# Cached-key logits with the queries held still on four column parts of TensorE

## Chip, cores and metric

The kernel runs on one core of one Trainium2 chip, in one launch. The metric is the device time of the whole program in microseconds (us). Its engines are TensorE (PE; PEld is its loading of weights), the vector engine (DVE), ScalarE (ACT), GpSimd (POOL) and SyncE (SP), which issues the DMAs.

## What is computed

One layer of a decoder is applied to a prompt of 1024 tokens and to a sample group of 8 sequences of 4 new tokens (32 sample tokens). The change is in the attention of the sample group: each sample token has 12 heads in three groups of 4, and its logits run over the cached keys of its own sequence and over the new ones.

```python
# group g: dilation (1, 4, 16)[g], window (128, 512, 2048)[g]
idx = n_buf + arange(t)[:, None] - dil * arange(nk)[None, :]
logits = einsum('bthd,btkhd->bthk', q, k_all[:, idx]) * ATT_SCALE + bias.T
probs, lse = softmax_lse(where(valid, logits, NEG_INF))
o = einsum('bthk,btkhd->bthd', probs, v_all[:, idx])
# then the three groups' outputs of a head are mixed by softmax(lse)
```

The queries and keys are normalised first; the prompt has a banded attention of its own. Behind attention follow the output projection, a gated recurrent branch, a wide feed-forward block and a last gate.

## The kernel before

Every tensor has its features on the 128 partitions and its 1056 tokens (1024 prompt, 32 sample) along the free axis. The program is a prologue, the attention stage (`attention`, from L465), and the dense stages. Each engine has its own list of instructions, written out by the five functions `sync`, `gpsimd`, `scalar`, `vector` and `tensor`; semaphores tie them.

Attention goes through 12 steps, s = 3 × head + group. A step has nine beats, i = 0 to 8 (`walk`, L605). In beat i every engine does two things: its part of the projection of the *next* step's q, k or v (a third of the tokens of one of them: 24 passes, `project`, L1171) and its part of the attention of the *current* step (`cur`). For the current step TensorE turns v round in beats 0 to 2, computes the prompt's logits for pairs of 128-query blocks in beats 2 to 5 (`logits`, p = 0 to 3) and the samples' in beat 6 (p = 4), turns the probabilities round one beat after their logits (`transpose_probs`, L1249) and multiplies them with v another beat later (`values`, L1264). Between, the vector engine takes maxima and scales the probabilities (L988 to L994), and ScalarE takes exponentials.

The samples' cached keys are loaded by SyncE in four quarters (`load_cache`, L647) into two buffers of `kcache`, taken in turn. A quarter holds 2, 8 or 4 *cache slots* of 128 keys (groups 0, 1, 2), each with the 4, 1 or 2 queries that look at it (`CSLOT`, L45). `cached_logits` (L1233) handles quarter pc in beat pc + 2: for each slot the block of 128 × 128 keys is the stationary operand, and its queries are the moving columns. The result, keys × 32 queries, stands in the PSUM part `pLT`; ScalarE copies it to `lt_s` in beat 5 (L881 to L884), and TensorE transposes it beside the logits of the new keys in beat 6 (L1222 to L1225). The semaphore `kc_used` tells SyncE that a quarter has been read.

Other work shares these engines. The vector engine and GpSimd split each projection weight in a high and a low part (ScalarE the high, `w_hi`, L795; GpSimd the low, `w_lo`, L783). For groups 1 and 2 the vector engine multiplies the cached values itself, in beats 4 to 7 of the next step (`cached_values`, L1038); in group 1 of heads 1 to 3 it weighs and adds the previous head's outputs in beats 3 and 4 (`weigh`, `combine`, L1088 to L1108). A copy normalises the next step's q and k (L964); projection i needs what was normalised from the buffer that it overwrites (L1184).

Of the kernel before, what the change touches and what calls it, by code (L numbers as in the profile page):

```python
# [24 lines left out]
ACT = mybir.ActivationFunctionType  # L25
# [4 lines left out]
P = 128  # L30
# [173 lines left out]
def prologue(nc, ctx, a, shared):  # L204
# [40 lines left out]
    def sync(sp):  # L245
# [25 lines left out]
        sp.dma_start(shared["gqk"][:], a["g_qk"]).then_inc(S["once"], 16)  # L271
        sp.dma_start(shared["same_seq"][:], a["same_seq"]).then_inc(S["once"], 16)
        for g in range(NG):
            sp.wait_ge(S["bias_copied"], 2 * (g + 1))
            sp.dma_start(bias_dram[g], brow[:, g, :]).then_inc(S["bias_stored"], 16)
# [189 lines left out]
def attention(nc, ctx, a, shared):  # L465
# [31 lines left out]
    same_seq = alloc("same_seq", [NS, NS])  # L497
    lt_s = alloc("lt_s", [P, NS])
    L = alloc("L", [P, 2, 2, 2 * P])
# [23 lines left out]
    shared.update(att_hi=att_hi, att_lo=att_lo, lo_at=lo_at, hi_at=hi_at, o_at=o_at, e_at=e_at, gqk=gqk, same_seq=same_seq,  # L523
                  m_all=m_all, s_all=s_all, L=L)
    assert hi_at - lo_at >= 4 * HG * T

    S = shared["S"]
    for n in ("w0_loaded w1_loaded whi wlo bias_loaded kc0_loaded kc1_loaded vc_loaded k_stored v_stored lse_stored e_loaded "
              "att_stored att_loaded att_hi att_lo once init2 initp proj sq_done ssum ln_done rs_done normed ones_done sq_hi_done sq_lo_done v_out vt_psum vt_done ga_out "
              "s_psum newb max_done nmax_done exp_done rcp_done p_norm pt_psum pt_ready o_psum o_ready new_used lt_ready "  # L530
              "kc_used lns lse_done lse_psum lse_copied mix_loaded mix_max sub ex mix_sum rec mixed mix_stored prod comb_a "
              "comb").split():
        S[n] = sem("at_" + n)

    earlier = {"probs_stored": ("once", 32), "probs_loaded": ("wp_lo", PKD), "vals_prod": ("p_hi", PKD), "vals_sum": ("wp_hi", PKD),
               "vals_done": ("sq_x", KD)}
# [85 lines left out]
    pO, pX = (shared["pair"][:, c] for c in range(2))  # L622
    pLT, pSS, pLSE = pX[:, 0:NS], pX[0:NS, P:2 * P + NS], pX[0:NG * SLOTS, 384:512]

# [153 lines left out]
    def gpsimd(pool):  # L778

        def split_lo(b):  # L780
            pool.wait_ge(S["whi"], b + 1)
            nk = KD if b < NQ else HG
            pool.tensor_tensor(w_lo[:, b % 2, 0:nk], w_raw[:, b % 2, 0:nk], w_hi[:, b % 2, 0:nk].bitcast(F32), ALU.subtract).then_inc(S["wlo"], 1)  # L783

        def body(cur, nxt, i):
            if i % 3 == 0:
                split_lo(3 * nxt + i // 3 + 1)
        walk(body)

    def scalar(act):  # L790
# [67 lines left out]
        def body(cur, nxt, i):  # L858
# [16 lines left out]
            if cur is not None:  # L875
                j, g = divmod(cur, NG)
                if cur == NSTEP and i in (4, 5, 6):
                    split_head(i - 4)
                if core and 0 <= i - 2 < PAIRS:
                    exps(cur, i - 2)  # L880
                if core and i == 5:  # L881
                    act.wait_ge(S["kc_used"], 4 * (cur + 1))
                    wait(act, "s_psum", PAIRS * cur)
                    act.activation(lt_s[0:CK[g]], pLT[0:CK[g]], ACT.Copy).then_inc(S["lt_ready"], 1)  # L884
                if g == 0 and j and i == 0:
                    log_sums(j - 1)
                if g == 0 and j and i == 6:
                    weights(j - 1)
# [27 lines left out]
    def vector(dve):  # L916
# [242 lines left out]
        dve.wait_ge(S["initp"], 3)  # L1159
        wait(dve, "once", 16 * 2)  # L1160
        dve.tensor_scalar(gqk[:, 0:1], gqk[:, 0:1], SCALE, None, ALU.mult).then_inc(S["init2"], 1)
# [6 lines left out]
    def tensor(pe):  # L1168
# [48 lines left out]
        def logits(s, p):  # L1217
# [4 lines left out]
            if p == PAIRS - 1:  # L1222
                pe.wait_ge(S["lt_ready"], s + 1)
                pe.matmul(pSS[:, 0:NS], q[:, NP_:T], k[:, NP_:T], start=True, stop=True)
                ins = pe.transpose(pSS[:, NS:NS + CK[g]], lt_s[0:CK[g], :], ident[0:CK[g], 0:CK[g]])  # L1225
            else:
# [6 lines left out]
        def cached_logits(s, pc):  # L1233

            j, g = divmod(s, NG)
            pe.wait_ge(S[f"kc{pc % 2}_loaded"], 16 * (2 * s + pc // 2 + 1))
            if pc == 0:
                pe.wait_ge(S["normed"], 6 * (s + 1))
                wait(pe, "max_done", PAIRS * s)
                wait(pe, "lse_copied", j)  # L1240
            n = CSLOT[g] // 4
            w = 8 // n
            for c in range(n):
                at = 8 * pc + c * w
                ins = pe.matmul(pLT[0:CK[g], at:at + w], kc[:, pc % 2, c, 0:CK[g]], qkt[s % 2][:, 0, NP_ + at:NP_ + at + w],  # L1245
                                start=True, stop=True)
            ins.then_inc(S["kc_used"], 1)
# [53 lines left out]
        def body(cur, nxt, i):  # L1301
# [4 lines left out]
            if cur is not None:  # L1306
                j, g = divmod(cur, NG)
                if g == 0 and j and i == 1:
                    lse_transpose(j - 1)
                if core and 0 <= i - 2 < 4:  # L1310
                    cached_logits(cur, i - 2)
# [1301 lines left out]
def layout(i):  # L2613
# [6 lines left out]
    of = np.arange(NS) // DS  # L2620
    out["same_seq"] = np.where(of[:, None] == of[None, :], 0, NEG).astype(np.float32)
    w_in = i["w_in"][0]
    att = 3 * NG * HG * HD
# [53 lines left out]
```

## Time and profile before

| | |
|---|---|
| median of 3 runs | 2085.67 us (2081.07 to 2087.2) |
| profiled execution, first to last instruction | 2086.8 us |
| TensorE busy | 2035.7 us, 98% |
| weight loads busy | 2001.3 us, 96% |
| vector engine, ScalarE, GpSimd busy | 1178.7, 883.0, 778.5 us |
| chain that ended last | TensorE 82%, GpSimd 5%, vector engine 4% |

A busy TensorE counts passes that overlap, so 98% doesn't mean that it is at its peak. What a pass costs is read from the distance of its start to the next start. The chain follows back, from the last instruction, what each one waited for: its shares tell on whose time the end depends.

### The profile page before, as it was taken

How to read it: one execution, taken by the hardware profiler on the slowest of the kernel's cores; microseconds unless marked ns; L12 is line 12 of the kernel's file. 1: busy time of each engine (PE TensorE's matmuls, PEld its weight loads, DVE VectorE, ACT ScalarE, POOL GpSimd, SP SyncE). 2: the span in 40 equal slices, each digit the busy share in tenths (PEclk: the TensorE clock that was granted, in tenths of full speed). 3: DMA queues.
4: the chain of work that ended last, by engine and by line, in shares of the span. 5: the costliest groups of instructions: out<-in, count | busy, mean ns of one | idle time of the engine just before them, and what ended most of it. 6: DMA issues, size and time to landing. Idle time of an engine off the chain costs nothing.

```text
span 2086.8 us, 35359 instructions
## 1 busy us (share of the span) xinstructions
PE 2035.7 (98%) x14064; PEld 2001.3 (96%) x14064; DVE 1178.7 (56%) x1811; ACT 883.0 (42%) x1581; POOL 778.5 (37%) x594
## 2 busy tenths in 40 slices
PE   8999999999999999999999999999999899999998
PEld 6999999999999999999999999999999899999998
DVE  7433555555664532777712434767676667776654
ACT  6444444444433332666711234434344544444531
POOL 0111111111111122222222134555555799999830
PEclk9999999999999999999999999999999999999999
DMA  8124334344344422111111133243444654444132
GB/s 289 54 83 158 124 117 175 129 117 178 105 147 156 110 65 69 46 40 45 41 52 51 52 124 114 103 155 141 143 152 164 219 166 155 155 145 145 59 137 83
DMA packets 99670, 248.44 MB, mean 119 GB/s; under 512 B 22683, under 2 KB 35335, under 8 KB 97427
## 3 DMA queue, kind: packets, MB, share of 16 engines
q1 hardware_dynamic: 99508, 246.20, 35.7%
q8 instruction: 112, 1.84, 0.4%
q14 instruction: 50, 0.41, 0.1%
HBM read 193.65 MB, written 54.87 MB: 119 GB/s over the span
## 4 chain that ended last, share of the span: by engine, by line
PE 82%; POOL 5%; DVE 4%; issue 3%; ACT 3%; DMA 2%; SPq 0%; ACTq 0%; POOLq 0%; DVEq 0%
PE ps L1778 27%; PE ps L1832 25%; PE ps L1191 22%; POOL dn_lo L2226 3%; PE ps L1270 1%; PE ps L1245 1%; PE ps L1229 1%; DMA dn_raw<-w_ds 1%; PE ps L1261 1%; PE ps L1859 1%; PE ps L1202 1%; PE ps L1212 1%; PE ps L1203 0%; PE ps L1849 0%; POOL w_lo L2208 0%
## 5 line engine op out<-in xcount | busy, mean ns | idle before, releaser
L1191 PE MATMUL ps<-act_lo,w_hi 128*128 128x352 f32 x1056 | 352.3, 334 | 1.3 <-ACT pe_stage L312 1.3
L1191 PE MATMUL ps<-act_hi,w_lo 128*128 128x352 f32 x1056 | 341.5, 323 | 0.0
L1191 PE MATMUL ps<-act_hi,w_hi 128*128 128x352 f32 x1056 | 340.8, 323 | 0.0
L783 POOL TENSOR_TENSOR w_lo<-w_raw,w_hi 128x1024 fp32r<-128x1024 f32 (+1 forms) x44 | 107.2, 2437 | 608.3 <-ACT w_hi L795 608.3
L2208 POOL TENSOR_TENSOR w_lo<-w_raw,w_hi 128x1024 fp32r<-128x1024 f32 (+1 forms) x54 | 133.3, 2469 | 377.2 <-ACT w_hi L1894 377.2
L1191 PEld LDWEIGHTS ps<-act_lo,w_hi 128*128 128x128 f32 x1056 | 200.0, 189 | 2.6 <-ACT pe_stage L312 1.6
L1191 PEld LDWEIGHTS ps<-act_hi,w_hi 128*128 128x128 f32 x1056 | 200.5, 190 | 0.1
L1191 PEld LDWEIGHTS ps<-act_hi,w_lo 128*128 128x128 f32 x1056 | 199.6, 189 | 0.0
L1832 PE MATMUL ps<-op_lo,dn_hi 128*128 128x264 f32 x896 | 185.0, 288 | 14.8 <-POOL dn_lo L2226 8.1
L1832 PE MATMUL ps<-op_lo,up_hi 128*128 128x264 f32 x896 | 183.6, 286 | 4.9 <-issue 3.9
L2379 DVE TENSOR_TENSOR x_res<-x_res,ps 128x528 f32<-128x528 f32 x208 | 141.6, 699 | 75.9 <-PE ps L1832 74.7
L1832 PE MATMUL ps<-op_hi,dn_lo 128*128 128x264 f32 x896 | 183.0, 286 | 0.0
L1832 PE MATMUL ps<-op_hi,dn_hi 128*128 128x264 f32 x896 | 182.6, 285 | 0.0
L1832 PE MATMUL ps<-op_hi,up_lo 128*128 128x264 f32 x896 | 182.3, 285 | 0.0
L1832 PE MATMUL ps<-op_hi,up_hi 128*128 128x264 f32 x896 | 182.2, 285 | 0.0
L1778 PE MATMUL ps<-act_lo,w_hi 128*128 128x352 f32 x768 | 167.1, 326 | 3.5 <-POOL w_lo L2208 3.5
L1778 PE MATMUL ps<-act_hi,w_lo 128*128 128x352 f32 x768 | 166.0, 323 | 0.0
L1778 PE MATMUL ps<-act_hi,w_hi 128*128 128x352 f32 x768 | 165.7, 324 | 0.0
L2226 POOL TENSOR_TENSOR up_lo<-up_raw,up_hi 128x512 fp32r<-128x512 f32 x80 | 124.3, 1555 | 103.0 <-ACT up_hi L2014 103.0
L2226 POOL TENSOR_TENSOR dn_lo<-dn_raw,dn_hi 128x256 fp32r<-128x256 f32 x160 | 157.3, 1004 | 13.9 <-ACT dn_hi L2014 13.1
L1832 PEld LDWEIGHTS ps<-op_lo,dn_hi 128*128 128x128 f32 x896 | 139.8, 190 | 18.1 <-POOL dn_lo L2226 10.6
L1832 PEld LDWEIGHTS ps<-op_lo,up_hi 128*128 128x128 f32 x896 | 139.6, 190 | 5.4 <-issue 5.3
(319 smaller groups left out, 4404.3 us busy)
## 6 DMA issues: line engine op xcount, KB each, us to landing
hid_raw<-hid_dram SPq DMA_DIRECT2D x56, 528.0 KB, 4.0
w_raw<-w_qkv SPq DMA_DIRECT2D x36, 512.0 KB, 4.9
hid_dram<-hid_stage SPq DMA_DIRECT2D x16, 1056.0 KB, 5.0
probs_bc<-probs_dram SPq DMA_DIRECT2D x8, 2048.0 KB, 9.7
up_raw<-w_us SPq DMA_DIRECT2D x32, 512.0 KB, 6.5
dn_raw<-w_ds SPq DMA_DIRECT2D x64, 256.0 KB, 4.0
hid_dram<-hid_stage SPq DMA_DIRECT2D x16, 792.0 KB, 3.5
kcache<-kc SPq DMA_DIRECT2D x16, 512.0 KB, 4.2
```

Source lines behind the costliest of these rows:

```text
L783: pool.tensor_tensor(w_lo[:, b % 2, 0:nk], w_raw[:, b % 2, 0:nk], w_hi[:, b % 2, 0:nk].bitcast(F32), ALU.subtract).then_inc(S["wlo"], 1)
L1191: ins = pe.matmul(pj[c][:, 0:CH], w[:, b % 2, k], x[:, k, c * CH:(c + 1) * CH], start=k == 0 and x is act_lo, stop=k == KD - 1 and w is w_lo)
L1202: pe.matmul(pN[:, 0:CH], ones_r[:], sq_lo[:, n % 2], start=True, stop=False)
L1212: ins = pe.transpose(pPT[:, x * P:(x + 1) * P], vT[:, u * P:(u + 1) * P], ident[:])
L1229: ins = pe.matmul(pS[:, x * 256:x * 256 + nb * P], q[:, u * P:(u + 1) * P], k[:, first * P:(first + nb) * P], start=True, stop=True)
L1245: ins = pe.matmul(pLT[0:CK[g], at:at + w], kc[:, pc % 2, c, 0:CK[g]], qkt[s % 2][:, 0, NP_ + at:NP_ + at + w], start=True, stop=True)
L1261: ins = pe.transpose(pPT[:, at * P:(at + 1) * P], L[:, p % 2, x, b * P:(b + 1) * P], ident[:])
L1778: ins = pe.matmul(ps[s][:, c, 0:CH], w[:, k], at, start=k == 0 and x is lo, stop=k == nk - 1 and w is wlo)
L1832: ins = pe.matmul(out[:, q], w[:, k], x[:, at + k, q * QT:(q + 1) * QT], start=m in (1, 2, 7) and k == 0 and x is ol[o], stop=k == nk - 1 ...
L2208: pool.tensor_tensor(wlo[:, 0:nk], w_raw[:, s, 0:nk], whi[:, 0:nk].bitcast(F32), ALU.subtract).then_inc(S["wlo"], 1)
L2226: pool.tensor_tensor(lo, src, hi.bitcast(F32), ALU.subtract).then_inc(S["wlo_p"], 1)
L2379: dve.tensor_tensor(dst, dst, chain(r, m), ALU.add).then_inc(S[f"e{m}"], 1)
```

## The change

The operands change places. In `cached_logits` a slot's queries are now stationary, as a block of 8 columns of which only its own are not zero, and the 128 keys of the slot stream through. The output of a slot is 8 partitions × 128 keys. Slot n goes to column part n mod 4 of TensorE, that is to PSUM partitions 32 × (n mod 4) onward; the 2, 8 or 4 slots of one part are accumulated into the same 8 partitions, each slot's queries in rows of their own. The quarters are taken two at a time, 0 and 1 in beat 3, 2 and 3 in beat 5. GpSimd makes the blocks (`spread_queries`: it zeroes `q_spread` and copies the step's 32 query columns to their places). ScalarE copies the four strips of 8 partitions into `lt_s`, whose other partitions were zeroed once. Instead of the transpose a matmul with a constant 0/1 matrix `fold`, loaded in the prologue, gathers the 32 rows.

```diff
+        sp.dma_start(shared["fold"][:], a["fold"]).then_inc(S["once"], 16)
...
+    qd = alloc("q_spread", [P, 256])
+    fold = alloc("fold", [P, NG, NS])
-    lt_s = alloc("lt_s", [P, NS])
+    lt_s = alloc("lt_s", [P, P])
...
+    def spread_at(g, slot):
+        t, j = divmod(slot, 4)
+        at = QW * (rounds(g) * j + t)
+        return qd[:, at:at + QW]
...
+        def spread_queries(s):
+            g = s % NG
+            w, n = per_slot(g), rounds(g)
+            wait(pool, "kc_used", 4 * s)
+            pool.memset(qd[:], 0.0).then_inc(S["spread"], 1)
+            pool.wait_ge(S["spread"], 2 * s + 1)
+            pool.wait_ge(S["normed"], 6 * (s + 1))
+            q = qkt[s % 2][:, 0, NP_:T].rearrange("p (t j x) -> p t j x", t=n, j=4)
+            pool.tensor_copy(spread_places(g), q).then_inc(S["spread"], 1)
...
-                    act.activation(lt_s[0:CK[g]], pLT[0:CK[g]], ACT.Copy).then_inc(S["lt_ready"], 1)
+                    act.wait_ge(S["lt_zero"], 1)
+                    for c in range(4):
+                        own = slice(32 * c, 32 * c + QW)
+                        ins = act.activation(lt_s[own], pLT[own], ACT.Copy)
+                    ins.then_inc(S["lt_ready"], 1)
...
-                ins = pe.transpose(pSS[:, NS:NS + CK[g]], lt_s[0:CK[g], :], ident[0:CK[g], 0:CK[g]])
+                ins = pe.matmul(pSS[:, NS:NS + P], fold[:, g], lt_s[:], start=True, stop=True)
...
-            n = CSLOT[g] // 4
-            w = 8 // n
+                pe.wait_ge(S["spread"], 2 * (s + 1))
+            n = rounds(g)
             for c in range(n):
-                at = 8 * pc + c * w
-                ins = pe.matmul(pLT[0:CK[g], at:at + w], kc[:, pc % 2, c, 0:CK[g]], qkt[s % 2][:, 0, NP_ + at:NP_ + at + w],
-                                start=True, stop=True)
+                t, col = divmod(n * pc + c, 4)
+                ins = pe.matmul(pLT[32 * col:32 * col + QW], spread_at(g, n * pc + c), kc[:, pc % 2, c], start=t == 0,
+                                stop=t == n - 1, skip_group_check=True)
             ins.then_inc(S["kc_used"], 1)
...
-                if core and 0 <= i - 2 < 4:
+                if core and i in (3, 5):
+                    cached_logits(cur, i - 3)
                     cached_logits(cur, i - 2)
```

The order of TensorE's instructions shows the new places. In beats 3 and 4 of the first step of group 1 (names are output<-operands: `ps` is PSUM, `L` the probabilities, `pt` their transposes, act and w the projection's) these rows stood, the second piece a beat later than the first:

```order
642 L1191 MATMUL ps<-act_hi,w_lo 128x352
643 L1245 MATMUL ps<-qkt_72,kcache 128x1 x8
644 L1229 MATMUL ps<-qkt_72 128x128
645 L1229 MATMUL ps<-qkt_72 128x256
646 L1261 MATMUL ps<-ident,L 128x128 x3
```

```order
672 L1191 MATMUL ps<-act_hi,w_lo 128x352
673 L1245 MATMUL ps<-qkt_72,kcache 128x1 x8
674 L1229 MATMUL ps<-qkt_72 128x128
675 L1229 MATMUL ps<-qkt_72 128x256
676 L1261 MATMUL ps<-ident,L 128x128 x3
677 L1270 MATMUL ps<-pt,v_tok 128x128 x3
```

Of the change, the same two beats (its lines are numbered some 40 higher):

```order
639 L1231 MATMUL ps<-act_hi,w_lo 128x352
640 L1285 MATMUL ps<-kcache,q_spread 8x128 x16
641 L1269 MATMUL ps<-qkt_72 128x128
642 L1269 MATMUL ps<-qkt_72 128x256
643 L1301 MATMUL ps<-ident,L 128x128 x3
```

```order
669 L1231 MATMUL ps<-act_hi,w_lo 128x352
670 L1269 MATMUL ps<-qkt_72 128x128
671 L1269 MATMUL ps<-qkt_72 128x256
672 L1301 MATMUL ps<-ident,L 128x128 x3
673 L1310 MATMUL ps<-pt,v_tok 128x128 x3
```

Beat 3 has the 16 matmuls of two quarters in a row, and beat 4 none between its projection and its logits.

On ScalarE, in beat 5 of the same step, the copy into `lt_s` stands between the exponentials (L832, L868) and the copy of the transposed probabilities (L842, L878). Before:

```order
128 L832 ACTIVATE L,s_all<-L,nmax 128x128
129 L832 ACTIVATE L,s_all<-L,nmax 128x256
130 L884 ACTIVATE lt_s<-ps 128x32
131 L842 ACTIVATE pt<-ps 128x384
132 L801 ACTIVATE qk_sq<-ps 128x352
```

Of the change:

```order
128 L868 ACTIVATE L,s_all<-L,nmax 128x128
129 L868 ACTIVATE L,s_all<-L,nmax 128x256
130 L923 ACTIVATE lt_s<-ps 8x128 x4
131 L878 ACTIVATE pt<-ps 128x384
132 L837 ACTIVATE qk_sq<-ps 128x352
```

Nothing moved there; one instruction became four.

## Rows read from the trace of the kernel before

**Rows 1.** The page: the span, and the chain that ended last by engine.

```profile
span 2086.8 us, 35359 instructions
...
PE 82%; POOL 5%; DVE 4%; issue 3%; ACT 3%; DMA 2%; SPq 0%; ACTq 0%; POOLq 0%; DVEq 0%
```

**Rows 2.** TensorE's timeline, group 1 of head 1, beat 2: start, length, line, form, passes.

```profile
303.32 1.84 PE L1245 MATMUL ps<-qkt,kcache 128*128 128x1 f32 x16
305.03 0.90 PE L1229 MATMUL ps<-qkt 128*128 128x128 f32 x4
```

**Rows 3.** TensorE's timeline, group 0 of head 2, beat 5.

```profile
422.30 0.51 PE L1245 MATMUL ps<-qkt,kcache 128*128 128x4 f32 x4
422.66 1.11 PE L1229 MATMUL ps<-qkt 128*128 128x256 f32 x4
423.61 0.60 PE L1261 MATMUL ps<-ident,L 128*128 128x128 f32 x4
424.05 1.06 PE L1270 MATMUL ps<-pt,v_tok 128*128 128x128 f32 x8
```

**Rows 4.** TensorE's timeline, group 2 of head 1, beat 4.

```profile
367.80 0.95 PE L1245 MATMUL ps<-qkt,kcache 128*128 128x2 f32 x8
368.61 0.69 PE L1229 MATMUL ps<-qkt 128*128 128x128 f32 x4
```

**Rows 5.** TensorE's timeline, group 1 of head 1, beat 6.

```profile
332.74 0.32 PE L1191 MATMUL ps<-act_hi,w_hi 128*128 128x352 f32 x1
332.89 0.32 PE L1191 MATMUL ps<-act_hi,w_lo 128*128 128x352 f32 x1
333.14 0.25 PE L1224 MATMUL ps<-qkt 128*32 128x32 f32 x2
333.32 0.28 PE L1225 MATMUL ps<-ident,lt_s 128*32 128x128 f32 x1
333.44 0.49 PE L1261 MATMUL ps<-ident,L 128*128 128x128 f32 x3
```

**Rows 6.** TensorE's timeline, group 1 of head 1, beats 4 and 5.

```profile
319.02 0.90 PE L1229 MATMUL ps<-qkt 128*128 128x128 f32 x4
319.98 0.55 PE L1261 MATMUL ps<-ident,L 128*128 128x128 f32 x3
...
321.17 0.43 PE L1191 MATMUL ps<-act_lo,w_hi 128*128 128x352 f32 x1
```

**Rows 7.** The vector engine's timeline, group 1 of head 1, beats 3 and 4.

```profile
313.05 0.28 DVE L1023 CUSTOM_DVE_ANT_0 L<-ps,bias 128x128 f32<-128x128 f32 x1 [2.28 <-issue]
...
313.90 1.25 DVE L1094 TENSOR_TENSOR o<-o,e_bc 128x1056 f32<-128x1056 f32 x1
...
317.20 1.96 DVE L1107 TENSOR_TENSOR o<-o,o 128x1024 f32<-128x1024 f32 x1
...
319.37 0.55 DVE L993 TENSOR_SCALAR L<-L,rsum 128x128 f32<-128x128 f32 x2
...
320.27 0.84 DVE L964 SCALAR_TENSOR_TENSOR qkt<-ps,gqk,qk_rs 128x320 f32<-128x320 f32 x2
```

**Rows 8.** ScalarE's groups by form: count | busy us, mean ns | idle before.

```profile
L842 ACT ACTIVATE pt<-ps 128x512 f32<-128x512 f32 x12 | 6.9, 579 | 0.3 <-PE ps L1270 0.3
...
L884 ACT ACTIVATE lt_s<-ps 128x32 f32<-128x32 f32 x12 | 2.1, 174 | 0.0
```

**Rows 9.** Timeline of all engines, group 2 of head 1, beats 6 and 7.

```profile
380.45 2.38 POOL L783 TENSOR_TENSOR w_lo<-w_raw,w_hi 128x1024 fp32r<-128x1024 f32 x1 [15.28 <-ACT w_hi L795]
...
381.73 2.18 DVE L1050 TENSOR_TENSOR probs_bc<-probs_bc,vcache 128x1024 f32<-128x1024 f32 x1
...
385.61 0.28 PE L1256 MATMUL ps<-ident,L 128*32 128x128 f32 x1
```

**Rows 10.** DMAs that load cached keys, in the view of their line (L652).

```profile
DMA to landing us min/median/max: 2.2/4.1/7.7
```

**Rows 11.** GpSimd's groups by form, the prologue's memset.

```profile
L296 POOL MEMSET L<- 128x1024 f32 x1 | 1.0, 951 | 0.0
```

More of the change, by code:

```diff
@@ L523, in attention @@
     shared.update(att_hi=att_hi, att_lo=att_lo, lo_at=lo_at, hi_at=hi_at, o_at=o_at, e_at=e_at, gqk=gqk, same_seq=same_seq,
-                  m_all=m_all, s_all=s_all, L=L)
+                  m_all=m_all, s_all=s_all, L=L, fold=fold)
     assert hi_at - lo_at >= 4 * HG * T
@@ L530, in attention @@
               "s_psum newb max_done nmax_done exp_done rcp_done p_norm pt_psum pt_ready o_psum o_ready new_used lt_ready "
-              "kc_used lns lse_done lse_psum lse_copied mix_loaded mix_max sub ex mix_sum rec mixed mix_stored prod comb_a "
+              "kc_used spread lt_zero lns lse_done lse_psum lse_copied mix_loaded mix_max sub ex mix_sum rec mixed mix_stored prod comb_a "
               "comb").split():
         S[n] = sem("at_" + n)
-    earlier = {"probs_stored": ("once", 32), "probs_loaded": ("wp_lo", PKD), "vals_prod": ("p_hi", PKD), "vals_sum": ("wp_hi", PKD),
+    earlier = {"probs_stored": ("once", 48), "probs_loaded": ("wp_lo", PKD), "vals_prod": ("p_hi", PKD), "vals_sum": ("wp_hi", PKD),
                "vals_done": ("sq_x", KD)}
@@ L622, in attention, with per_slot, rounds, spread_places @@
     pO, pX = (shared["pair"][:, c] for c in range(2))
-    pLT, pSS, pLSE = pX[:, 0:NS], pX[0:NS, P:2 * P + NS], pX[0:NG * SLOTS, 384:512]
+    pLT, pSS, pLSE = pX[:, 0:P], pX[0:NS, P:2 * P + NS], pX[0:NG * SLOTS, 384:512]
+    QW = 8
+    def per_slot(g):
+        return NS // CSLOT[g]
+    def rounds(g):
+        return CSLOT[g] // 4
+    def spread_at(g, slot):
+        t, j = divmod(slot, 4)
+        at = QW * (rounds(g) * j + t)
+        return qd[:, at:at + QW]
+    def spread_places(g):
+        w, n = per_slot(g), rounds(g)
+        at = qd[:]
+        return bass.AP(at.tensor, at.offset, [[256, P], [QW + w, n], [QW * n, 4], [1, w]])
     def sync(sp):
@@ L783, in split_lo @@
             pool.tensor_tensor(w_lo[:, b % 2, 0:nk], w_raw[:, b % 2, 0:nk], w_hi[:, b % 2, 0:nk].bitcast(F32), ALU.subtract).then_inc(S["wlo"], 1)
+        def spread_queries(s):
+            g = s % NG
+            w, n = per_slot(g), rounds(g)
+            wait(pool, "kc_used", 4 * s)
[4 more added lines that the diff above has]
+            pool.tensor_copy(spread_places(g), q).then_inc(S["spread"], 1)
         def body(cur, nxt, i):
@@ L787, in body @@
                 split_lo(3 * nxt + i // 3 + 1)
+            if i == 0 and cur is not None and cur < NSTEP:
+                spread_queries(cur)
+        pool.memset(lt_s[:], 0.0).then_inc(S["lt_zero"], 1)
         walk(body)
@@ L1159, in vector @@
         dve.wait_ge(S["initp"], 3)
-        wait(dve, "once", 16 * 2)
+        wait(dve, "once", 16 * 3)
         dve.tensor_scalar(gqk[:, 0:1], gqk[:, 0:1], SCALE, None, ALU.mult).then_inc(S["init2"], 1)
@@ L2621, in layout @@
     out["same_seq"] = np.where(of[:, None] == of[None, :], 0, NEG).astype(np.float32)
+    fold = np.zeros((P, NG, NS), np.float32)
+    for g in range(NG):
+        w = NS // CSLOT[g]
+        for s in range(NS):
+            t, col = divmod(s // w, 4)
+            fold[32 * col + w * t + s % w, g, s] = 1.0
+    out["fold"] = fold
     w_in = i["w_in"][0]
```

## Prediction

> **What bounds the kernel now.** I read the page first: TensorE owns 82% of the chain that ends last, so time taken from TensorE inside the attention stage is time taken from the kernel, as long as nothing else becomes late [rows 1]. Then I read TensorE's timeline of one step in each group, for the price of the code that goes. A matmul of 32-bit data runs as two passes, each with its own load of weights, and the passes against cached keys follow each other as the weights arrive: 16 passes of one query column hold TensorE from 303.32 to 305.03, 1.70 us, 0.107 each, however few columns move [rows 2]. In group 0 a quarter of the cache is 4 passes, 0.36 us; in group 2 it is 8 passes, 0.81 us [rows 3, 4]. There are 16 such runs in each group (4 heads, 4 quarters). The same rows price what comes instead: four transposes of 128 columns take 0.44, so 0.109 a pass, and four passes of 256 columns take 0.95 between two starts [rows 3]. So a pass that streams 128 keys costs as much as one that loads 128 weight columns. **Turning the operands round saves nothing by itself; all depends on whether passes on different column parts overlap.** Last I read the vector engine beside TensorE in beats 3 and 4 of group 1, where TensorE already waits for it [rows 6, 7].
>
> **The change part by part.**
>
> *Removed.* 16 × 0.36 + 16 × 1.70 + 16 × 0.81 = 45.9 us of runs against cached keys. The logits behind such a run are late too: four passes of 256 columns should take 8 × 0.109 = 0.87 and take 0.95, because their first weights are not hidden [rows 3]. In beats 2 and 4 no run stands ahead of them any more: 24 × 0.08 = 1.9 us less.
>
> *Added: 24 groups.* The one plain matmul with a 32-column output today shows what the change of array shape costs. The last projection pass starts at 332.89 where passes are 0.15 to 0.16 apart, and L1224 only at 333.14: 0.09 late. Its two passes stream 32 columns each (0.03); the transposes behind them start 0.18 after the first, some 0.10 more than weights and streams fill [rows 5]. So I take 0.09 in and 0.10 out. The last pass of a group adds its own stream, 0.11, before that, and the loads of the eight query columns and of the next logits' weights lie bare, about 0.05 over what they do today. Together 0.35 × 24 = 8.4 us.
>
> *Added: the passes.* 224 matmuls, that is 448 passes. Call p the time by which one matmul (two passes on one column part) moves TensorE on. No row has two column parts at work, so p is bounded. Upper end: nothing overlaps, 2 × 0.109 = 0.218. Lower end: four parts always overlap, 0.218 / 4 = 0.055. I take 0.115: both passes of a matmul use the same part, so the second must let the first finish its stream of 0.109, but the next matmul's first pass is on another part and can run beside that second one. 224 × 0.115 = 25.8 us. It is nearer the lower end because the order puts neighbours on different parts, and not at it because the two passes stand next to each other.
>
> *Moved: beat 4 of group 1 loses its cover.* In heads 1 to 3 the vector engine spends beat 3 weighing and adding the previous head's outputs: from the logits' end at 313.05 through L1094 and L1107 it reaches the probabilities (L993) at 319.37, and TensorE, which had them due at 319.76, transposes them at 319.98 and starts the next projection, on L964's results, at 321.17 [rows 6, 7]. That chain starts with the logits of beat 3 and does not shorten. Today a run of 1.70 lies inside it on TensorE; after the change none does. So what beat 4 saves there is waited out: 3 × (1.70 + 0.08) = 5.3 us given back. In the other steps the vector engine has no such work in beat 3, and I cost the lost cover there at nothing.
>
> *The fold.* One transpose pass becomes two plain passes of 128 columns, and the way out of the narrow shape now lies behind them: about 0.12 × 12 = 1.4 us.
>
> *ScalarE.* One copy of 32 columns (0.174) becomes four of 128 columns on 8 partitions. From the 512-column copy (0.579), a column costs 0.0008, so 128 take 0.25; overlapped as neighbours are, four cost some 0.6 more than the one [rows 8]. The transposes need lt_s a beat later, so that is hidden. Behind the copies stands the split of the weights, and behind it GpSimd's w_lo. In group 2 that subtraction (380.45, 2.38 us) keeps the vector engine's product at 381.73 for 2.18 us, and TensorE reaches its last transposes at 385.61 after a wait [rows 9]. Later by 0.6, it lengthens that wait in about three steps; with group 0's margin, 2.0 us in all.
>
> *Costed at nothing.* The load of the third quarter is issued once the first has been used, now a beat later; it lands 2.2 to 7.7 us after its issue [rows 10], and two projections of 24 passes, 0.16 each [rows 5], lie before its use. SyncE's weight loads behind it also move by a beat, with more than a beat to spare. GpSimd's zeroing and spreading (1024 columns of memset take 0.95, so 256 take about 0.3 [rows 11]) comes three beats before use. The one DMA more in the prologue lies ahead of a wait for other data.
>
> **The sum.** −45.9 − 1.9 + 8.4 + 5.3 + 1.4 + 2.0 = −30.7, plus 224 p. With p = 0.115 that is −4.9 us. The profiled execution spans 2086.8, 1.1 above the median of the timed runs, 2085.67; from the median the forecast is **2080.8 us**. The dense stages behind attention only start earlier.
>
> **The rivals.** All three turn on p: the change breaks even at p = 30.7 / 224 = 0.137.
>
> *One after the other* (slower). The parts do not overlap for 32-bit operands: p = 0.218, 48.8 us of passes, +18.1, **2103.8 us**. For it: no row of this kernel shows two matmuls at once, and each group then pays 0.35 for nothing. Against it: consecutive passes do overlap loads with streams, so TensorE handles more than one instruction at a time.
>
> *Four at once* (faster). The passes of a matmul queue on their part without holding up the next part: p = 0.055, 12.3 us, −18.4, **2067.3 us**. For it: the order visits all four parts in turn, and two quarters are joined so that group 0 has four. Against it: passes so far start strictly in the order of the program. The Trainium skill, "TensorE: Matmul & The Clock Gate", section "Part 3: Packing small matmuls", says that matmuls on different column parts start about 4 ns apart and that a pack takes hardly more than one matmul; by that rule this rival would be the likeliest, and no run so far shows it. The same section also says that matmuls start and end in the order of the program, which speaks for my p and against this rival.
>
> *A new wait.* The third quarter's keys, the spread queries or lt_s come late and TensorE stands in beats 5 or 6: with 0.5 us in each of 12 steps, +1.1 instead of −4.9, **2086.8 us**. The margins above speak against it.
>
> **How the numbers follow.** My case has 0.42, four at once 0.30, one after the other 0.20, a new wait or something like it 0.08. A measurement of this kernel tells 0.3%, 6.3 us, from no change; that needs p below 0.109, just outside my own case, whose other terms are uncertain by some 4 us. So my case is within that bound 0.62 of the time, faster a third, slower 0.05. Faster: 0.30 + 0.42 × 0.33 = 0.44. Slower: 0.20 + 0.02 + 0.02 + some of the new waits, 0.27. The rest, 0.29, is no difference. The range takes in "four at once" with 2 us of margin, 2065, and above it the new wait and p up to 0.185, 2097; it leaves out p = 0.218 and little else. My case alone holds 2076 to 2086.
>
> **What would show it.** In the changed kernel's TensorE timeline the group of 16 matmuls in beat 3 of group 1 should last about 2.1 us between its start and the logits' (3.7 if one after the other, 1.1 if four at once), starts of passes in pairs some 0.11 apart. L1224's neighbours keep their 0.25. The transposes of beat 4 of group 1 should wait about 2 us for L993 in heads 1 to 3 and not in head 0. ScalarE should show 48 copies into lt_s of about 0.25. I am wrong if a group of n matmuls does not last about 0.25 + 0.115 n from its first start to that of the logits, or if attention ends earlier without the kernel doing so.

## Result and the profile after

The changed kernel takes **2066.31 us** (median of 4 runs, 2065.86 to 2067.3) against 2085.3 for the kernel before (4 runs, 2081.07 to 2087.2): 19.0 us less, ratio 0.9909 (95% interval 0.9896 to 0.9922). The forecast was 2080.8, with a range from 2065 to 2097; the rival "four at once" had said 2067.3. The measured time lies in the range because that was wide enough to take in the rival; p, the term on which the forecast turned, did not hold, as the section on the reasons shows.

The page of the changed kernel, where rows 1 stood:

```profile
span 2064.4 us, 35460 instructions
...
PE 80%; POOL 7%; DVE 5%; ACT 3%; DMA 3%; issue 2%; SPq 0%; POOLq 0%; ACTq 0%; DVEq 0%
```

The profiled execution is 22.4 us shorter than the one before, the medians only 19.0; the section on the reasons comes back to that. TensorE's timeline of the changed kernel, at the places of rows 3, 4 and 2, 6 (start, length, line, form, passes):

```profile
409.37 0.41 PE L1285 MATMUL ps<-kcache,q_spread 128*8 128x128 f32 x8
409.71 1.13 PE L1269 MATMUL ps<-qkt 128*128 128x256 f32 x4
...
349.85 0.62 PE L1285 MATMUL ps<-kcache,q_spread 128*8 128x128 f32 x16
350.40 0.71 PE L1269 MATMUL ps<-qkt 128*128 128x128 f32 x4
...
299.51 1.06 PE L1285 MATMUL ps<-kcache,q_spread 128*8 128x128 f32 x32
300.50 0.92 PE L1269 MATMUL ps<-qkt 128*128 128x128 f32 x4
...
305.75 0.82 PE L1269 MATMUL ps<-qkt 128*128 128x128 f32 x4
308.41 0.55 PE L1301 MATMUL ps<-ident,L 128*128 128x128 f32 x3 [1.85 <-DVE L L1033]
```

From the start of a group to that of the logits are 0.34, 0.55 and 0.99 us for 4, 8 and 16 matmuls: **0.12 + 0.0545 n**. So p = 0.0545, a quarter of two passes of 0.109. The same view cut off 0.1, 0.2 and 0.3 us after the group's start shows how:

```profile
299.51 0.30 PE L1285 MATMUL ps<-kcache,q_spread 128*8 128x128 f32 x4
299.51 0.41 PE L1285 MATMUL ps<-kcache,q_spread 128*8 128x128 f32 x8
299.51 0.52 PE L1285 MATMUL ps<-kcache,q_spread 128*8 128x128 f32 x12
```

Four passes begin within 0.1 us and last 0.30 together; every further four add 0.11. (The profile models the ends of passes; the reading rests on their starts.) Four column parts stream at the same time. The prediction had said that it is wrong if a group doesn't last 0.25 + 0.115 n: it doesn't. The last row of the timeline above is the price: in beat 4 of group 1 TensorE waits 1.85 us for the probabilities (L1033, once L993), where it waited some 0.2 [rows 6]. The view of waits (TensorE, attention stage; total, times, longest) has that wait three times, and a second one, new:

```profile
PE ps L1301 <- DVE L L1033: 5.5, 3, 1.9
PE ps L1296 <- DVE L L1033: 4.2, 6, 1.0
```

The second stands where rows 9 were read. Timeline of all engines, group 2 of head 1, beats 5 to 7, of the changed kernel:

```profile
363.88 1.09 ACT L923 ACTIVATE lt_s<-ps 8x128 f32<-8x128 f32 x4
...
367.21 1.04 ACT L831 ACTIVATE w_hi<-w_raw 128x1024 fp32r<-128x1024 f32 x1
368.32 2.39 POOL L805 TENSOR_TENSOR w_lo<-w_raw,w_hi 128x1024 fp32r<-128x1024 f32 x1 [15.46 <-ACT w_hi L831]
368.71 3.08 DVE L1090 TENSOR_TENSOR probs_bc<-probs_bc,vcache 128x1024 f32<-128x1024 f32 x1
...
373.49 0.28 PE L1296 MATMUL ps<-ident,L 128*32 128x128 f32 x1 [1.01 <-DVE L L1033]
```

The four copies take 1.09 us where one took 0.17. Behind them on ScalarE stands `w_hi`, and behind that GpSimd's `w_lo` (these two engines make the two parts of a weight; the vector engine has no share in it). Both are later by that much. Before, `w_lo` began 1.28 ahead of the vector engine's product and that product took 2.18 [rows 9]; now it begins 0.39 ahead and the product takes 3.08. Alone, the same product takes 1.22 (shown below). TensorE waits 1.01 for what comes behind it.

### The profile page after: what moved, and what is told of

Its sections match the earlier page's. It is cut to its first block, busy times and chain, and to the rows that moved or that the text cites. A ratio compares the mean times of both kernels' runs of the same rounds, so it can differ in the third digit from the quotient of the medians.

```text
span 2064.4 us, 35460 instructions
## 1 busy us (share of the span) xinstructions
PE 2006.8 (97%) x14076; PEld 1958.6 (95%) x14076; DVE 1186.2 (57%) x1811; ACT 893.7 (43%) x1617; POOL 783.7 (38%) x619
## 3 DMA queue, kind: packets, MB, share of 16 engines
q8 instruction: 113, 1.85, 0.4%
## 4 chain that ended last, share of the span: by engine, by line
PE 80%; POOL 7%; DVE 5%; ACT 3%; DMA 3%; issue 2%; SPq 0%; POOLq 0%; ACTq 0%; DVEq 0%
PE ps L1819 27%; PE ps L1873 23%; PE ps L1231 22%; POOL dn_lo L2267 4%; PE ps L1310 2%; PE ps L1269 1%; DMA dn_raw<-w_ds 1%; DVE probs_bc L1090 1%; PE ps L1301 1%; DMA pe_dram<-pe_stage 1%; PE ps L1285 1%; POOL dn_raw L2285 1%; POOL dn_raw L2279 1%; PE ps L1900 1%; POOL dn_sum L2278 1%
```

## Experiments

### Does each column part work on its own passes?

*Half the stream.* Only 64 keys of a slot go through TensorE.

```diff
-                        ins = act.activation(lt_s[own], pLT[own], ACT.Copy)
+                        ins = act.activation(lt_s[own, 0:64], pLT[own, 0:64], ACT.Copy)
...
-                ins = pe.matmul(pLT[32 * col:32 * col + QW], spread_at(g, n * pc + c), kc[:, pc % 2, c], start=t == 0,
+                ins = pe.matmul(pLT[32 * col:32 * col + QW, 0:64], spread_at(g, n * pc + c), kc[:, pc % 2, c, 0:64], start=t == 0,
```

> Only 64 of a slot's 128 keys stream through (the logits of the other keys are left out), and ScalarE copies 64 columns. Theory (a part is busy as long as a pass streams): the step between two passes on one part falls from 0.109 to about 0.055, so 16 matmuls last 8 x 0.055 + 0.12 = 0.56 instead of 0.99. Rival (loads of weights or the issue of passes set the pace, 0.027 a pass): the groups keep 0.99, 0.55 and 0.34.

TensorE's timeline, first group of 16 matmuls:

```profile
153.47 0.63 PE L1285 MATMUL ps<-kcache,q_spread 128*8 128x64 f32 x32
154.03 0.92 PE L1269 MATMUL ps<-qkt 128*128 128x128 f32 x4
```

0.56 us, as the first theory had it: a part is busy as long as a pass streams, and neither loads of weights nor issue set the pace of the full stream. (The whole kernel, 2065.48 in one run, gained almost nothing by it. In the steps of group 1 of heads 1 to 3 the vector engine sets the time, and this execution had a mean granted clock of 0.991 against 0.994.)

*Two parts instead of four.*

```diff
-                        ins = act.activation(lt_s[own], pLT[own], ACT.Copy)
+                        ins = act.activation(lt_s[own], pLT[32 * (c % 2):32 * (c % 2) + QW], ACT.Copy)
...
-                ins = pe.matmul(pLT[32 * col:32 * col + QW], spread_at(g, n * pc + c), kc[:, pc % 2, c], start=t == 0,
+                ins = pe.matmul(pLT[32 * (col % 2):32 * (col % 2) + QW], spread_at(g, n * pc + c), kc[:, pc % 2, c], start=t == 0,
```

> All slots go to two of the four column parts (slots of parts 2 and 3 overwrite or add to the rows of parts 0 and 1, so the samples' logits against cached keys are not the right ones). Theory (a part works on one pass at a time, parts run side by side): 16 matmuls are 16 passes on each of two parts, 16 x 0.109 + 0.12 = 1.86 us; 8 last 0.99 and 4 last 0.55. Rival (the issue of passes limits, 0.027 each): 0.99, 0.55 and 0.34 as with four parts.

```profile
156.04 1.92 PE L1285 MATMUL ps<-kcache,q_spread 128*8 128x128 f32 x32
157.89 0.92 PE L1269 MATMUL ps<-qkt 128*128 128x128 f32 x4
```

1.85 us for 16 matmuls, twice as long: two parts, half the pace. The kernel took 2078.33 (one run). Parts are what the pace comes from.

*Part by part.* The same matmuls on the same four parts, in another order.

```diff
+            if pc % 2 == 0:
+                return
             n = rounds(g)
-            for c in range(n):
-                t, col = divmod(n * pc + c, 4)
...
+            for x in sorted(range(2 * n), key=lambda x: x % 4):
+                t, col = divmod(n * (pc - 1) + x, 4)
...
-            ins.then_inc(S["kc_used"], 1)
+            ins.then_inc(S["kc_used"], 2)
```

> The same matmuls on the same column parts, but a group visits one part after the other: all slots of part 0, then of part 1, and so on (4 in a row in group 1, 2 in group 2; group 0 has one slot a part and keeps its order). Theory (look-ahead without limit: each part has its own line of passes): the groups keep their lengths, 0.99, 0.55 and 0.34, and the time is 2066. Rival (TensorE starts passes in the program's order and a pass waits only for its own part): the 16 matmuls need 29 x 0.109 = 3.2 us and the 8 need 13 x 0.109 = 1.4, 24 us more in all, about 2090. A line of a few passes for each part would lie between.

TensorE's timeline of this kernel (its L1287 is L1285): the first group of 16, and the first four passes of another such group, cut off there:

```profile
155.78 2.38 PE L1287 MATMUL ps<-kcache,q_spread 128*8 128x128 f32 x32
158.08 0.92 PE L1269 MATMUL ps<-qkt 128*128 128x128 f32 x4
...
303.85 0.60 PE L1287 MATMUL ps<-kcache,q_spread 128*8 128x128 f32 x4
```

Neither theory: 2.30 us for 16, between 0.99 and 3.2, while the 8 of group 2 keep 0.57. The first four passes now take 0.60, one after another, where four on different parts take 0.30; the second part joins at the fifth. That fits a short line of passes in front of each part: while one pass streams, about three more for the same part can wait without stopping the passes behind them. Then the last part starts 3 × 4 passes late and has 8 of its own, 20 × 0.109 = 2.18, and with the fixed 0.12 that is the 2.30 measured. With 4 passes on each part (group 2) nothing is lost. The line of three is inferred from these lengths; no record names the part of a pass. The kernel took 2076.32 (one run): **the order over the parts is worth some 10 us** of the changed kernel's time (9.0 by the attention stage of the two traces).

### Is it the grouping or the turned operands?

*Grouping alone,* with the old operands:

```diff
-                if core and 0 <= i - 2 < 4:
+                if core and i in (3, 5):
+                    cached_logits(cur, i - 3)
                     cached_logits(cur, i - 2)
```

> The kernel before with its quarters taken two at a time, in beats 3 and 5, and nothing else: keys still stand, queries stream. Theory (the gain is in the operands and the parts): runs of 0.72, 3.4 and 1.62 us, 45.9 in all as before, 1.9 less for the weights behind the runs, and 3 to 5 more where beats 3 and 5 of group 1 get 3.4 each: about 2087. If runs of one-column passes are what TensorE's clock falls after (twice in the trace of before, 1.5 us each, in beat 3 of group 1 of heads 0 and 2), the clock falls oftener or longer here. Rival (grouping itself is the gain, since the kernel then waits less): below 2075.

Measured: 2104.08 us (4 runs, 2097.03 to 2107.17), ratio 1.0089 to the kernel before (1.0072 to 1.0106); slower by 17, and the forecast of 2087 was wrong. Grouping is not the gain. Part of why it loses shows in the clock. The stretches of beats 3 and 4 of group 1 (length, busy time and count of TensorE, its weight loads, vector engine, ScalarE, GpSimd; granted clock; DMA), first of the kernel before, heads 0 to 2 (head 3 took 15.00 at 1.00):

```profile
153.80:169.90 16.10, 16.10 (x106) 15.90 (x106) 6.58 (x30) 6.87 (x18) 2.37 (x1) 0.89 0.67 237
306.10:321.20 15.10, 15.05 (x107) 14.39 (x106) 10.95 (x31) 6.87 (x18) 2.35 (x1) 1.00 0.73 269
457.40:474.00 16.60, 16.52 (x106) 15.88 (x105) 10.96 (x31) 6.87 (x18) 2.36 (x1) 0.90 0.67 245
```

of grouping alone, heads 0 to 3:

```profile
150.00:164.60 14.60, 14.60 (x107) 14.40 (x106) 6.59 (x29) 6.88 (x18) 2.35 (x1) 1.00 0.50 187
302.50:320.80 18.30, 18.18 (x107) 17.34 (x106) 11.01 (x30) 6.88 (x18) 2.35 (x1) 0.81 0.61 232
457.00:473.90 16.90, 15.07 (x107) 14.41 (x106) 10.96 (x31) 6.88 (x18) 2.35 (x1) 1.00 0.67 257
610.10:628.80 18.70, 18.21 (x106) 17.41 (x105) 10.99 (x31) 6.88 (x18) 2.35 (x1) 0.82 0.59 224
```

Where the clock fell, a stretch is 1.4 to 1.8 us longer than where it did not; beat 5 of heads 0 and 3 has a fall as well. Over whole runs the mean granted clock is 0.984 to 0.988 here (mean 0.9853) and 0.992 to 0.993 in seven runs of the kernel before beside it (mean 0.9927). A mean lower by 0.0074 over 2090 us is 15.5 us of the full clock. In the kernel before, the stretch of 16.60 us at a mean of 0.90, lower by 0.10 or 1.66 us, took 1.5 longer than that at 1.00; by that ratio, an estimate, the lower clock cost 14 us.

The other part is no matter of the clock: the stretch at 457.00 has no fall and is still 1.8 longer than that at 306.10. Beat 5 is 1.8 longer too and beat 2 is 1.8 shorter, so heads 1 to 3 lose 1.8 each, 5.3 in all, just above the expected "3 to 5 more". The 1.9 for the weights did not come: a joined run takes 3.49 for two of 1.70. The two parts, 14 and 5.3, add up to somewhat more than the 17 measured.

*One quarter a beat,* with the new operands:

```diff
-                if core and i in (3, 5):
-                    cached_logits(cur, i - 3)
+                if core and 0 <= i - 2 < 4:
                     cached_logits(cur, i - 2)
```

> One quarter in each of beats 2 to 5, as before the change, with the new operands: four groups a step of 2, 8 or 4 matmuls. Theory: a group costs its longest part's passes and a fixed 0.12, so it lasts 0.34, 0.55 and 0.34 (group 0 uses two of its four parts), and about 0.17 more goes into and out of the narrow shape. A step of group 0 then has 1.0 us more, of group 1 and 2 0.6 each; less the steps of group 1 where the vector engine sets the time of beats 3 to 5, some 7 us more, 2073 to 2075. Rival (the change of shape is hidden by the waits around it): 2066 to 2068.

```profile
151.02 0.62 PE L1285 MATMUL ps<-kcache,q_spread 128*8 128x128 f32 x16
151.57 0.92 PE L1269 MATMUL ps<-qkt 128*128 128x128 f32 x4
```

Groups of 2, 8 and 4 last 0.32, 0.55 and 0.34, as expected, and the time is 2075.94 (one run), just above the expected 2073 to 2075. Joining two quarters is worth about 10 us (one run; 8.7 by the attention stage of the two traces), almost half of the gain, but only with operands that use the four parts.

### What sets the time of beat 4 in group 1?

*Groups in beats 2 and 4,* so that one lies in the wait:

```diff
-                if core and i in (3, 5):
-                    cached_logits(cur, i - 3)
+                if core and i in (2, 4):
                     cached_logits(cur, i - 2)
+                    cached_logits(cur, i - 1)
```

> The two groups stand in beats 2 and 4 instead of 3 and 5. Theory (lost cover): in beat 4 of group 1, heads 1 to 3, the vector engine's chain from the logits of beat 3 sets the time, and TensorE waits 1.85 us there. A group of 16 matmuls (0.99, with its change of shape 1.24) put into that wait costs nothing and is gone from beat 5: 3 x 1.24 = 3.7 us less, about 2062.6, and the three waits for L1033 fall from 5.5 us in all to about 1.8. Rival (margins): the spread queries or the third quarter of keys, which now have a beat less, come late; TensorE then waits in beats 2 or 4 and the time is 2066 or more.

Measured: 2069.69 us (4 runs, 2068.75 to 2070.69; ratio to before 0.9923, 0.9908 to 0.9938). Not 3.7 less than the changed kernel but some 3 more, and neither theory's reason: nothing comes late in beat 2, and the wait is still there, behind the group (TensorE's timeline, beat 4):

```profile
305.05 1.06 PE L1285 MATMUL ps<-kcache,q_spread 128*8 128x128 f32 x32
306.04 0.92 PE L1269 MATMUL ps<-qkt 128*128 128x128 f32 x4
308.91 0.55 PE L1301 MATMUL ps<-ident,L 128*128 128x128 f32 x3 [1.94 <-DVE L L1033]
```

So in this kernel the chain does not start with the logits of beat 3. Its start, GpSimd's and the vector engine's timelines, beat 3:

```profile
300.35 2.40 POOL L805 TENSOR_TENSOR w_lo<-w_raw,w_hi 128x1024 fp32r<-128x1024 f32 x1 [16.79 <-ACT w_hi L831]
...
301.35 1.42 DVE L1068 TENSOR_SCALAR nmax<-m_all 128x2 f32<-128x2 f32 x1
302.79 1.24 DVE L1134 TENSOR_TENSOR o<-o,e_bc 128x1056 f32<-128x1056 f32 x1
```

Beat 3 has no group here, its logits come 1.2 us earlier in the beat, and the vector engine's L1068 then meets `w_lo` and takes 1.42 us instead of 0.18, until `w_lo` ends at 302.75. The same place in the changed kernel, and with half the stream:

```profile
299.93 2.37 POOL L805 TENSOR_TENSOR w_lo<-w_raw,w_hi 128x1024 fp32r<-128x1024 f32 x1 [15.60 <-ACT w_hi L831]
302.14 0.18 DVE L1068 TENSOR_SCALAR nmax<-m_all 128x2 f32<-128x2 f32 x1
302.34 1.24 DVE L1134 TENSOR_TENSOR o<-o,e_bc 128x1056 f32<-128x1056 f32 x1
...
297.59 2.37 POOL L805 TENSOR_TENSOR w_lo<-w_raw,w_hi 128x1024 fp32r<-128x1024 f32 x1 [15.58 <-ACT w_hi L831]
299.38 0.61 DVE L1068 TENSOR_SCALAR nmax<-m_all 128x2 f32<-128x2 f32 x1
```

In the changed kernel L1068 comes just as `w_lo` ends and is not held up: there the chain does start with the logits. Counted from the first pass of beat 3's projection, the logits' first maxima start after 6.92 us in the kernel before and 6.31 in the changed one, and the weighing (L1094, L1134) moves with them, from 7.77 to 7.18. With half the stream the maxima start after 5.88 and here after 5.10, but the weighing only after 7.18 and 7.21. So the chain has two starts, the logits and the end of `w_lo`; the change used up the distance between them, and what comes earlier than that is lost. Behind L1068 the list runs without a gap to the probabilities. The beat's work on TensorE moved; the end did not, and beat 2, with 1.2 us more, is not hidden by anything: each of the three steps got 1.1 to 1.6 us longer.

*Weigh and add later* (on top of the one copy of the next part):

```diff
+                if core and i == 4 and j and g == 1:
+                    combine(j - 1, 0)
+                    dve.wait_ge(S["comb_a"], j)
                 if core and 0 <= i - 4 < PAIRS - 1:
                     copy_out(cur, i - 4)
...
                         weigh(j - 1, 0)
                         weigh(j - 1, 1)
-                        combine(j - 1, 0)
-                    elif i == 4:
+                        if not core:
+                            combine(j - 1, 0)
+                    elif i == (5 if core else 4):
                         weigh(j - 1, 2)
+                        if not core:
+                            combine(j - 1, 1)
+                    elif i == 6 and core:
                         combine(j - 1, 1)
```

> One copy into lt_s, and in group 1 of heads 1 to 3 the vector engine adds the previous head's group-1 output (combine, part 0) after beat 4's maxima instead of in beat 3, and weighs and adds its group-2 output in beats 5 and 6 instead of beat 4. Theory (the vector engine's own list, from GpSimd's w_lo of beat 3 on, sets the time of beats 3 to 5 there): the probabilities of beat 4 are ready 2.1 us earlier, the three waits of 1.85 go, and beats 4 and 5 fall from 8.09 and 7.39 us towards the 5.8 and 7.05 of head 0: 4 to 7 us less than with the one copy alone. Rival (the wait has another source, the exponentials or the projections): beat 4 stays near 8.1.

**2055.2 us** (4 runs, 2054.25 to 2057.34), ratio 0.9849 to before (0.9833 to 0.9865), 7.9 less than the one copy alone on the same chip (2063.09, below), 0.9 over the upper end of what was expected. TensorE's timeline, beat 4 of the same step:

```profile
305.25 0.82 PE L1273 MATMUL ps<-qkt 128*128 128x128 f32 x4
305.91 0.49 PE L1306 MATMUL ps<-ident,L 128*128 128x128 f32 x3
```

The transposes follow the logits at once; the three waits are gone. From the start of one beat's projection to that of the next, beat 4 falls from 8.09 to 6.03 us in these heads and beat 5 from 7.39 to 7.04. The vector engine's list was what TensorE waited for. This version is faster than both kernels. (One wait of 1.3 us for the same line is left, in the last step.)

### Are ScalarE's four copies the new wait in beat 7?

```diff
-                    for c in range(4):
-                        own = slice(32 * c, 32 * c + QW)
-                        ins = act.activation(lt_s[own], pLT[own], ACT.Copy)
-                    ins.then_inc(S["lt_ready"], 1)
+                    act.activation(lt_s[:], pLT, ACT.Copy).then_inc(S["lt_ready"], 1)
...
-        pool.memset(lt_s[:], 0.0).then_inc(S["lt_zero"], 1)
+        dve.memset(pLT, 0.0).then_inc(S["lt_zero"], 1)
```

> ScalarE copies all 128 partitions of the part at once into lt_s (one instruction instead of four; the rows between the strips are zeroed once in PSUM). Theory (late copies): the four copies of 1.09 us make w_hi, and GpSimd's w_lo behind it, 0.9 late; the vector engine's product then shares its whole length with w_lo (3.09 instead of 2.17), and TensorE waits 0.55 to 1.0 for the samples' probabilities in six steps, 4.2 us in all. One copy of about 0.27 gives some 0.8 of each back: 3 to 4 us less, 2062 to 2063. In the last step the vector engine may then meet w_lo one product earlier again, as before the change, and lose 1.2 there. Rival (TensorE is early): the waits are there because TensorE arrives earlier than before, and the copies do not matter: the six waits stay near 4.2 and the time near 2066.

2063.45 us (4 runs, 2060.87 to 2065.19; ratio to before 0.9896, 0.988 to 0.9913), just above the expected 2062 to 2063. The same place as above, in this kernel:

```profile
361.05 0.26 ACT L919 ACTIVATE lt_s<-ps 128x128 f32<-128x128 f32 x1
...
364.51 2.38 POOL L805 TENSOR_TENSOR w_lo<-w_raw,w_hi 128x1024 fp32r<-128x1024 f32 x1 [14.48 <-ACT w_hi L830]
365.88 2.09 DVE L1085 TENSOR_TENSOR probs_bc<-probs_bc,vcache 128x1024 f32<-128x1024 f32 x1
369.66 0.28 PE L1293 MATMUL ps<-ident,L 128*32 128x128 f32 x1
370.83 1.22 DVE L1085 TENSOR_TENSOR probs_bc<-probs_bc,vcache 128x1024 f32<-128x1024 f32 x1
```

`w_lo` is 1.37 ahead of the product again, the product takes 2.09, and TensorE does not wait. (The last row is the same product with no `w_lo` beside it.) The view of waits shows both halves of the expectation, the six waits gone and the one of the last step back (4 × instead of 3 ×, 6.8 instead of 5.5):

```profile
PE ps L1298 <- DVE L L1028: 6.8, 4, 1.9
```

The same kernel and the changed one ran once more, beside the version with weighing later, on one chip:

> The one copy into lt_s again, beside the changed kernel of the same call: 3 to 4.5 us less than it, by the six waits for the samples' probabilities that it removes (4.2 us) and the 1.2 that the last step loses.

> The changed kernel, unchanged, beside the others of this call on one chip: 2066 to 2068, and again without a fall of TensorE's clock in the attention stage, or with one (1.5 us) if such falls come at random in group 1.

2063.09 (2058.05 to 2064.46) against 2066.0 us (2064.17 to 2068.74): 2.9 less, just below the expected 3 to 4.5, and 4.2 less 1.3 by the view of waits. The attention stage of the traces is 4.4 us shorter in the first pair and 3.2 in this one, where a fall of the clock took back about 1.0.

### Does the clock belong to the change?

> The kernel before, unchanged, for a second trace. Theory (the falls of TensorE's clock in beat 3 of group 1 belong to the old runs): falls to the lower level again in the attention stage, in beats of group 1, and none there with the new kernel. Rival (they come at random): none, or in other stretches.

The second trace of the kernel before (2088.58 us) has one fall in beats 3 and 4 of group 1 instead of two, in head 1 instead of heads 0 and 2. Three microseconds of it:

```profile
304.20:307.30 3.10, 3.10 (x13) 3.10 (x12) 1.62 (x7) 2.53 (x8) 0.00 (x0) 0.50 0.83 311
```

13 passes where 3.1 us hold 20 of 0.16. Both traces of the changed kernel have a granted clock of 1.00 in all four stretches; head 1 of the first:

```profile
295.20:309.60 14.40, 12.55 (x106) 11.46 (x106) 10.88 (x30) 6.88 (x18) 2.37 (x1) 1.00 0.61 227
```

Not the same head each time, but group 1 both times: three falls in eight steps of group 1. With runs of 3.49 us instead of 1.70 it is three steps of four, with two falls in beat 5 beside the two above. So the falls come by chance, and longer runs of one-column passes go with more of them. They do not need such runs: in the ten traces with the new operands six of 40 steps of group 1 had one (two with half the stream, two with groups in beats 2 and 4, one with two parts, one with the one copy). Each of these six began in beat 4 of heads 1 to 3, within the wait of about 2 us for L1033 or less than 1 us behind it. The one copy, second time (the wait, then the fall):

```profile
597.30:599.20 1.90, 0.06 (x1) 0.00 (x0) 1.86 (x6) 0.00 (x0) 0.00 (x0) 1.00 0.95 390
599.30:602.40 3.10, 3.10 (x14) 3.10 (x15) 2.81 (x11) 1.26 (x6) 0.00 (x0) 0.50 0.91 385
```

What in such runs and waits brings the clock down stays open.

## Why the forecast held, and where it was off

The measured time lies in the range, but 14.5 us below the number. Step by step, by the beats of the two profiled executions (from projection to projection in TensorE's timeline):

| step of the prediction | forecast, us | traces, us |
|---|---|---|
| removed runs | −45.9 | −45.9 |
| weights behind the runs | −1.9 | −1.9 (in beat 2, 0.08 to 0.11 beyond the run) |
| fixed cost of 24 groups | +8.4 | 24 × (0.118 + 0.087) = +4.9 |
| 224 matmuls × p | 224 × 0.115 = +25.8 | 224 × 0.0545 = +12.2 |
| cover lost in group 1 | +5.3 | beat 4: +5.4, beat 5: +1.1 |
| cover lost elsewhere | 0 | group 2, beat 4: 3 × 0.29 = +0.9 |
| fold | +1.4 | +1.7 |
| ScalarE's copies | +2.0 | +5.5, and −1.3 in the last step |
| falls of the clock | – | −3.1 |
| sum | −4.9 | −20.5 |

A further 1.7 us of the 22.4 lie ahead of attention and are no part of the change (the second beat of the stage starts anywhere from 89.2 to 92.4 us in these traces, with either operands). The medians are 19.0 apart here and 20.6 on the chip of the later runs (2066.0 against 2086.61). The −17.4 of the rows without the clock fit that: the two traces of the kernel before have three falls of 1.5 us in attention, those of the changed one none, which makes some 2.3 more for an execution, 19.7.

That the range held is luck as far as p goes: it reached down to 2065 to take in the rival. The errors on both sides of the sum are 13.6 us from p and 3.5 from the fixed cost, against 2.2 too little for ScalarE and 2.1 for lost cover.

**The step that failed: p.** "Both passes of a matmul use the same part, so the second must let the first finish its stream … but the next matmul's first pass is on another part and can run beside that second one." The first half holds: on one part a pass follows the last by 0.109. The second is too narrow: a pass that waits for its part does not hold up those behind it, up to about three. So the rival's mechanism, "the passes of a matmul queue on their part without holding up the next part", is the one that the order over the parts, two parts and half a stream all bear out. The argument against it, "passes so far start strictly in the order of the program", rested on rows in which no two passes lay on different parts, and could not have shown it. The rival's sum, 2067.3, came within 1 us of the measured time. The Trainium skill, "TensorE: Matmul & The Clock Gate", section "Part 3: Packing small matmuls", says that a pack costs hardly more than one matmul; the traces agree, since four matmuls took 0.34 us and two (one quarter a beat) 0.32. The Trainium skill says in the same section that matmuls start and end in the order of the program. That does not fit the passes of this kernel: in that order 16 matmuls part by part need 3.2 us and took 2.30.

**Turning the operands round saves nothing by itself** fits: a pass streams for 0.109 as a load did, and on one part 16 matmuls would need 32 × 0.109 = 3.5 us, what two old runs took (2 × 1.70). No run put all on one part; on two they took 1.85, half of that. So the gain is in the overlap.

**Beat 4 of group 1** was forecast to the tenth, 5.3 against 5.4, and by the mechanism that was named: the vector engine's chain moved with the logits of beat 3, and beat 4 stayed at 8.09 us. But "that chain starts with the logits of beat 3" is half of it. The end of GpSimd's `w_lo` is a second start, and after the change the two coincide, which is why neither moving the group nor a shorter stream helped, and why taking work off the vector engine's list did. In beat 5 of the same steps and in beat 4 of group 2 cover was lost as well (1.1 and 0.9), which was costed at nothing.

**ScalarE's copies.** The mechanism, copies, `w_hi`, `w_lo`, product, TensorE, was the one that happened; its size was not. I took 0.6 us more for the copies, overlapped, and three steps. They did not overlap: four of 0.27 took 1.09, against 0.17 that is 0.92 more. Beat 7 became longer by 0.92 in three steps of group 2, 0.54 in three of group 0 and 0.3 in the last step, and beat 6 by 0.25 in three steps of group 1: 5.5 in all. In the last step the same delay removed a wait of 1.2 us in beat 6, since `w_lo` came behind the vector engine's scaling (L993, L1033) and not on it; with the one copy that wait is back.

**The fixed cost** came out at 0.21 for 0.35: the last stream's 0.11 is there, the way into the narrow shape is 0.09 as taken, and the 0.10 for the way out and 0.05 for bare loads did not show. The chances (0.42 for my p, 0.30 for four at once) favoured the wrong one of the two. Spread queries, keys and the longer DMA wait, costed at nothing, cost nothing: no wait for them stands in the view of waits.

## What to carry to other kernels

A 32-bit matmul with few stationary columns costs its stream on one column part and leaves three parts idle: give neighbours in the program different parts, and keep no more than four passes (two matmuls) in a row on one. Before pricing a wait that an edit uncovers, look for everything that can start the late engine's list: here another engine's subtraction ended just where the logits now came, so that logits still earlier gained nothing, and the edit that paid was on the vector engine's own list. A helper copy that is hidden from its reader can still delay what stands behind it on its own engine: ask that of every instruction that becomes four.

## What the runs showed of the hardware

- Four column parts take 32-bit passes (8 stationary columns each) at once: four in 0.30 us, every further four 0.11. A pass of 128 columns holds a part for 0.109, one of 64 for 0.056.
- Passes need not wait for those ahead of them on another part: part by part, a second part joined after four passes of the first, with four more of the first still to come, and 16 matmuls took 2.30 us where the strict order of the program needs 3.2.
- GpSimd's subtraction held up operations of the vector engine on SBUF until it ended: a product of 1.22 us took 3.08 and ended 1.08 behind the subtraction, and an operation on two columns took 1.42 instead of 0.18. Operations that read PSUM beside it kept their lengths (L1063, 0.29 and 0.42). The Trainium skill, "Trainium Architecture — The Big Picture", section "What this means for kernel authors", says that these two engines contend for a shared pair of ports, by an exclusive lock; these rows agree.
- Four copies from PSUM by ScalarE, 8 partitions × 128 columns each, took 1.09 us, one of 128 partitions × 128 columns 0.26.
- With runs of one-column passes of 3.49 instead of 1.70 us the mean granted clock was 0.985 instead of 0.993, and the kernel 17 us slower, of which an estimated 12 to 14 belong to the clock.
